# The first half of x on SyncE's DMA queue, in contiguous rows, in a decoder layer on eight cores

### What does this kernel compute?

```python
def reference(x, c, w_ada, b_ada, w_in, ...):          # x (1, 8192, 2048) float32
    mod = (silu(c) @ w_ada + b_ada)[:, None, :]         # w_ada (2048, 6144)
    shift, scale, gate = jnp.split(mod, 3, axis=-1)
    h = x * (1.0 + scale) + shift
    proj = h @ w_in                                     # w_in (2048, 5632)
    q, k, v, g_attn, glu_a, glu_b, g_conv = jnp.split(proj, SPLIT_POINTS, axis=-1)
    y_attn = banded_sink_attention(q, k, v, rel_bias, sinks) * silu(g_attn)
    y_conv = conformer_conv(glu_a, glu_b, ...) * silu(g_conv)
    y = jnp.concatenate([y_attn, y_conv], axis=-1) @ w_out
    return layer_norm(ALPHA * x + gate * y, ln_g, ln_b)
```

### Which lines change?

x comes as two arrays, laid out by the host so that each partition's part of a transfer is one contiguous row: `xa` (2 x 544 values) for transfers 0 to 7, `xb` (2 x 608) for 8 to 15. They are written contiguously to `xst` too. Transfers 0 to 7 are asked for by SyncE right after its four constants, 8 to 15 by GpSimd as before. The two halves have semaphores of their own. GpSimd's order of the other transfers stays.

```diff
-    xT_d = dram("xT", [128, KC, TT])
+    xa_d = dram("xa", [8, 128, 2 * 544])
+    xb_d = dram("xb", [8, 128, 2 * XW])
...
+    def x_landed(n):
+        alike = [m for m in range(n + 1) if m % NXS == n % NXS and (m < 8) == (n < 8)]
+        return (d_xa if n < 8 else d_xb)[n % NXS], 16 * len(alike)
+
     def x_wait(e, n):
-        e.wait_ge(d_x[n % NXS], 16 * (n // NXS + 1))
+        e.wait_ge(*x_landed(n))
+
+    def x_load(e, n):
+        x_d, w = (xa_d, 544) if n < 8 else (xb_d, XW)
+        if n >= NXS:
+            e.wait_ge(s_h, 2 * (n - NXS) + 2)
+            x_wait(e, n - NXS)
+        e.dma_start(out=A(xst[n % NXS], 0, [[1, 2 * w]]), in_=x_d.ap()[n % 8, :, :]).then_inc(x_landed(n)[0], 16)
...
             e.dma_start(out=oht[:, :], in_=oh_d.ap()).then_inc(d_oh, 16)
+            for n in range(8):
+                x_load(e, n)
             e.wait_ge(s_ebv, 1)
...
-            def x_load(n):
-                tg, p = n // 8, n % 8
-                lo, w = (col(-32), 544) if tg == 0 else (col(512), XW)
-                if n >= NXS:
-                    e.wait_ge(s_h, 2 * (n - NXS) + 2)
-                    e.wait_ge(d_x[n % NXS], 16 * (n // NXS))
-                e.dma_start(out=xst[n % NXS][:, :, 0:w], in_=xT_d.ap()[:, 2 * p:2 * p + 2, lo:lo + w]
-                            ).then_inc(d_x[n % NXS], 16)
...
             ada_load(0)
-            x_load(0)
             ada_load(1)
             ada_load(2)
-            x_load(1)
             ada_load(3)
             ada_load(4)
-            x_load(2)
...
                 ada_load(2 * p)
-                x_load(p)
...
             for n in range(8, 16):
-                x_load(n)
+                x_load(e, n)
...
-                e.activation(out=hT[:, kc, lo:lo + w], in_=xst[n % NXS][:, kc % 2, 0:w], func=AF.Identity,
+                e.activation(out=hT[:, kc, lo:lo + w], in_=A(xst[n % NXS], (kc % 2) * w, [[1, w]]), func=AF.Identity,
```

More of the change, by code:

```diff
@@ L580, in build @@
         d_res = [sem("d_res%d" % i) for i in range(NRES)]
-        d_x = [sem("d_x%d" % i) for i in range(NXS)]
+        d_xa = [sem("d_xa%d" % i) for i in range(NXS)]
+        d_xb = [sem("d_xb%d" % i) for i in range(NXS)]
         d_wb = [sem("d_wb%d" % i) for i in range(NWB)]
@@ L1522, in make_in_maps @@
         m = dict(shared)
-        m.update(xT=xT, xs=np.ascontiguousarray(x2[s0:s0 + T]), cpack=cpi)
+        xa = np.ascontiguousarray(xT[:, :, 608:].reshape(128, 8, 2 * 544).transpose(1, 0, 2))
+        xb = np.ascontiguousarray(xT[:, :, :XW].reshape(128, 8, 2 * XW).transpose(1, 0, 2))
+        m.update(xa=xa, xb=xb, xs=np.ascontiguousarray(x2[s0:s0 + T]), cpack=cpi)
         maps.append(m)
```

### Where does the old version spend its time?

One profiled execution on the slowest core, in us unless ns is written; L12 is line 12 of the kernel. 1 busy time (PEld: TensorE's weight loads), 2 busy tenths in 40 slices (PEclk: granted clock), 3 DMA queues, 4 the chain that ended last, 5 costly groups with the idle time before them and its releaser, 6 DMA issues.

```text
span 666.0 us, 11574 instructions; the slowest of 8 cores (660.4 to 666.0 us)
## 1 busy us (share of the span) xinstructions
PE 531.5 (80%) x3698; PEld 268.8 (40%) x3752; DVE 477.2 (72%) x811; ACT 310.7 (47%) x694; POOL 53.2 (8%) x94
## 2 busy tenths in 40 slices
PE   1111101579999999999999999999998999999992
PEld 1111101234544447644455554544443444444441
DVE  1000000059999989999999899999999658948886
ACT  1111111118312158652999997999959216102211
POOL 2211113001000000000000000000021000000000
PEclk9999999969999989999999999999998999999998
DMA  8999999998944584334525987357549982171523
GB/s 137 178 183 183 181 185 186 183 252 211 164 81 89 79 147 93 65 61 77 111 49 95 155 155 128 64 93 117 110 65 155 161 287 93 64 252 64 197 120 126
DMA packets 19195, 89.84 MB, mean 135 GB/s; under 512 B 2208, under 2 KB 2368, under 8 KB 12352
## 3 DMA queue, kind: packets, MB, share of 16 engines
q0 software_dynamic: 13440, 75.54, 60.3%
q1 hardware_dynamic: 5696, 13.57, 6.1%
HBM read 139.06 MB, written 8.79 MB: 222 GB/s over the span
## 4 chain that ended last, share of the span: by engine, by line
PE 59%; DMA 21%; issue 8%; ACT 5%; DVE 5%; DVEq 0%; SPq 0%; POOL 0%; ACTq 0%; POOLq 0%
PE psf L749 35%; PE psf L934 17%; DMA wb<-wada 13%; DMA wres<-wslabs 4%; DVE vT L1265 3%; DMA wb<-wslabs 2%; PE psf L800 2%; DMA oht<-onehot 2%; PE psf L866 1%; PE psf L906 1%; ACT P L1058 1%; PE psf L854 1%; ACT Pb L1068 1%; ACT L1058 1%; PE psf L878 1%
## 5 line engine op out<-in xcount | busy, mean ns | idle before, releaser
L749 PE MATMUL psf<-hT,wb 128*128 128x512 bf16 (+1 forms) x1309 | 259.3, 351 | 5.0 <-ACT sgcT L1011 1.2
L1265 DVE SCALAR_TENSOR_TENSOR vT<-uT,cpk,vT 128x512 f32<-128x512 f32 x300 | 206.6, 745 | 3.1 <-ACT vT L1033 1.0
L749 PEld LDWEIGHTS psf<-hT,wb 128*128 128x128 bf16 x1344 | 115.0, 98 | 132.9 <-issue 6.8
L749 PE MATMUL psf<-chl,wb 128*128 128x2 bf16 x768 | 23.4, 164 | 96.3 <-DMA wb<-wada 96.3
L1170 DVE COPY mtmp<-psf 128x2 f32<-128x2 f32 x16 | 2.6, 160 | 118.8 <-PE psf L749 118.8
L969 ACT ACTIVATE hT<-xst,modT,s1T 128x544 bf16<-128x544 f32 (+1 forms) x32 | 26.3, 861 | 107.7 <-DVE s1T L1175 63.7
L749 PEld LDWEIGHTS psf<-chl,wb 128*128 128x128 bf16 x768 | 22.2, 101 | 100.3 <-issue 99.1
L934 PE MATMUL psf<-woutb,yTa 128*128 128x512 bf16 x251 | 60.5, 379 | 0.6 <-DVE sgcT L1326 0.3
L934 PE MATMUL psf<-woutb,sgcT 128*128 128x512 bf16 x251 | 60.7, 379 | 0.3
L1058 ACT ACTIVATE P<-psf,nm 128x161 f32<-128x161 f32 x128 | 48.6, 395 | 4.8 <-DVE nm L1273 4.2
L1068 ACT ACTIVATE Pb<-P,rden 128x160 bf16<-128x160 f32 x128 | 44.1, 421 | 1.1 <-PE psf L866 1.0
(11 more groups left out here) (147 smaller groups left out, 641.4 us busy)
## 6 DMA issues: line engine op xcount, KB each, us to landing
wb<-wada POOLq DMA_DIRECT2D x24, 1024.0 KB, 19.3
wb<-wslabs POOLq DMA_DIRECT2D x19, 1024.0 KB, 11.6
woutb<-wout POOLq DMA_DIRECT2D x16, 512.0 KB, 15.8
vT<-xs SPq DMA_DIRECT2D x7, 1024.0 KB, 11.1
out<-vT POOLq DMA_DIRECT2D x6, 1024.0 KB, 4.7
xst<-xT POOLq DMA_DIRECT2D x8, 608.0 KB, 35.9
xst<-xT POOLq DMA_DIRECT2D x8, 544.0 KB, 21.6
wres<-wslabs POOLq DMA_DIRECT2D x2, 1024.0 KB, 31.1
```

Source lines behind the costliest of these rows:

```text
L749: ins = e.matmul(out, lhsT=l, rhs=r, start=(i == 0), stop=(i == len(pairs) - 1))
L1265: e.scalar_tensor_tensor(out=acc[:, lo:lo + n], in0=ub[:, 2 + j + lo:2 + j + lo + n], scalar=cpk[:, C_CW + r * 31 + j:C_CW + r * 31 + j + ...
```

### How fast was the old version?

| | before |
|---|---|
| time, median of 3 runs | 668.95 us (667.33 to 669.69) |
| profiled execution | 667.56 us, span of its slowest core 666.0 us |
| spans of the eight cores | 660.4 to 666.0 us |
| TensorE / VectorE / ScalarE / GpSimd busy | 80% / 72% / 47% / 8% |
| chain that ended last | TensorE 59%, DMA 21%, issue 8% |
| in that chain: `wb<-wada`, `wres<-wslabs` | 13%, 4% |

### Did it help?

Run time went down by 0.51%.

The changed kernel took 665.89 us (median of 8 runs) against 668.73 us for the kernel before (median of 8 on the same chip). The ratio is 0.9949, 95% interval 0.9935 to 0.9964: 0.5% or about 3.4 us faster. Three of the eight runs of the changed kernel (691.92 to 756.99 us) had one die at a lower clock; the ratio leaves them out, and the median of the other five is 665.54 us.

A forecast was written before the change was run, and what follows sets the result against it. The prediction took the kernel to be bound by transfers where the change acts, until the first resident slab lands. Longer rows for x's first half were to save 1.8 us: 668.95 - 1.8, about 667.1 us, range 663.0 to 670.5.

The forecast's parts named there:

- within 0.3%: Outcome case for the whole kernel: the time changes by no more than 0.3% either way; chance 0.45.
- faster by over 0.3%: Outcome case for the whole kernel: the time falls by more than 0.3%; chance 0.40.
- transfers bound the stretch, and the end moves with the slab: Until the first resident slab lands (140.1 us), TensorE waits for transfers; then it is dense, so the end moves as much.
- the sum stays: Up to 140 us: first two or three weight chunks land later, later ones earlier; the total to 140 us is the same.
- the second half's rows give little: Second half of x: in longer rows it lands before its use and gives little.
- the stage ends when its bytes have been moved: Before the dense products: DMA engines always busy (share 1.01), no byte removed, so the queue holding the bytes does not matter.
- what longer rows save: First half of x, 4.46 MB in 13.5 us: longer rows save 10 to 15%, slab lands 1.3 to 2 us earlier.
- The stretch at 333 GB/s: Second half of x, rows of 2,432 bytes: moved at 333 GB/s against 325 to 335 elsewhere, so short rows cost little.
- the term that was in the sum: Longer rows for the first half of x, before the slab lands: 1.8 us taken off the total time.
- The strongest way to slower: Weight chunks: both queues alternate, chunk buffers run dry, slab lands 3 us later, 672 us; slower at all had chance 0.15.

### Why was the prediction right or wrong?

**The main cause.** The kernel became 0.51% faster (ratio 0.9949, 0.9935 to 0.9964) because the first half of x is laid out and read in one contiguous row of 4,352 bytes per partition and transfer instead of two of 2,176. With that alone, every transfer still on GpSimd's queue in the old order and the second half of x in short rows, the kernel took 664.32 us, ratio 0.9938 (0.9926 to 0.9951). With contiguous rows for the second half alone the ratio was 0.9991 (0.9979 to 1.0003), with SyncE's queue and the early request but short rows 0.9993 (0.9979 to 1.0008). The short rows drove the 16 DMA engines apart. Each of them brings a part of every transfer and marks it when it is done. When the first resident slab was due, the piece of w_in on which the dense products wait, its 16 marks lay 10.2 us apart, and TensorE waits for the last. After the change they lie 4.1 us apart, with the first half's rows alone 4.8 us. The last mark moved from 139.8 to 135.5 us, and the rest of the span is as long as before (524.3 and 524.7 us).

**Direction and size.** The forecast was 667.1 us, 1.8 us faster, in a range of 663.0 to 670.5. Faster was right and the time lies in the range; the size was about half of the measured 3.4 us. The forecast itself (0.27%) lay in the case "within 0.3%", which had the highest chance, 0.45; what came was the case "faster by over 0.3%", with 0.40. That 1.8 us came so near is in part luck, as two errors below show.

**Right: transfers bound the stretch, and the end moves with the slab.** The slab landed 4.3 us earlier (mean of the cores), and the mean span fell by 3.9 us. TensorE is dense from there on.

**Right in the outcome: the queue and the early request bring no gain of their own that shows.** The prediction said that x is asked for at about 2 us, that the first two or three weight chunks land later and the later ones earlier, and that the sum stays. Six of the eight pieces were asked for at 2.9 to 6.9 us, the last two only at 25.3 and 41.5 us, when a staging buffer was free. So more chunks were late than was said: chunks 3 to 11 landed 1.1 to 6.1 us later, and only the last three clearly earlier, by 1.9 to 5.0 us (means of the cores). On the slowest core the link that waited for a chunk until 58.9 us now waits until 64.9 us, the last chunk is used at 129.7 instead of 133.7 us. SyncE's queue with short rows left the time where it was (ratio 0.9993); the rows with the first half of x asked for early on GpSimd's queue reached 0.9947 without SyncE. What asking early may add to the rows is smaller than these times resolve: the slab landed at 135.5 and 135.9 us in the two kernels with rows and early requests, at 136.2 to 136.8 us in the three with rows and late ones.

**Right: the second half's rows give little** (with them alone the ratio was 0.9991).

**Wrong: "the stage ends when its bytes have been moved".** That was the failed step. It treats the 16 DMA engines as one pipe. The slab is complete when the last engine has moved its part, and those that are done early do not help: they run on into later transfers, which is why the DMA share stays full and hides it. Before, 44.1 MB had been read when the slab was complete, of which 42.2 MB were needed; after, 42.9 MB. The 1.2 MB less are about 3.6 us at 323 GB/s (an estimate), most of the 4.3 us by which the slab came earlier.

**Mis-sized in passing: what longer rows save.** It was estimated at 10 to 15% of the time of x; measured, an x packet fell from 272 to 224 ns, 18%. (The stretch at 333 GB/s from which the prediction took that short rows cost little could not show it: 0.2 of its 1.3 MB are the bias table, and with long rows the same stretch has 314 GB/s.) Per DMA engine that is 64 packets x 48 ns = 3.1 us. But the packets of the weights grew from 783 to 798 ns, 144 x 15 ns = 2.2 us per engine, so 0.9 us is left, and the mean of the 16 marks indeed moved by 0.8 us. The likely reading is that the engines share a rate of about 323 GB/s, so that a gap that one leaves is taken by the others: the quickest quarter of the 16 KB packets take 624 to 625 ns, 26 GB/s, which would be 420 GB/s for 16 engines, and all together read 322 to 324. Had the engines been in step before, shorter packets would have brought under 1 us, half of the forecast. So there are two errors, one in each direction: the term that was in the sum was about twice too large, and a larger one, about 3.5 us of spread, was not in it.

**The strongest way to slower** (x and the first chunks disturb each other so that the slab lands 3 us later) did not come about in the change. A part of it shows with short rows on SyncE's queue, asked for early: the engines read 317 GB/s instead of 322 and the mean of the slab's marks came 2.1 us later, which ate up most of what the smaller spread between first and last mark (6.9 instead of 10.2 us) gave.

**Open.** Which DMA engines fall behind, and why short rows slow some more than others: the trace does not name the engine of a packet. Nor do the runs separate what the new layout changes at once. There is one row instead of two, it is written to the staging buffer in one stretch, and it lies elsewhere in memory: the old rows start at byte 2,432 of a row of 4,608 bytes, and 73,728 bytes lie between one partition's and the next, while the new ones lie end to end. The second half, whose old rows start at byte 0, is a hint that the number of rows is not all of it: its packets became only 7% shorter (261 to 243 ns), those of the first half 26% (272 to 202 ns), though in other company. Long rows in the old place would tell. Rows for both halves alone had 0.9967 (0.9952 to 0.9981), rows for the first half alone 0.9938; the slabs landed 0.5 us apart (136.7 and 136.2 us), and the rest of this difference lies behind the slab (525.0 against 523.6 us) and stays open; the two ran on different chips, each against the kernel before on its own. The rows of the second half alone did not make that part longer (523.3 us).

### What carries over to other kernels?

A full DMA share says that engines are busy, not that they work on the transfer that is waited for: compare the bytes read when a transfer completes with the bytes that had to be there, and the first of its 16 marks with the last. Try a layout of the inputs in which a partition's part of a transfer is one contiguous row, first of all for transfers that share a queue with large ones which something waits for. A compute engine for which a small transfer comes last time after time (here ScalarE, seven times) can be a sign of engines that have come apart; the wait that is put down to it (44.0 us) is not its price, as the piece came at most 1.6 us after the other thing that was waited for.

### What did the runs show of the hardware that was not expected?

- The 16 engines can be 10.2 us apart after 140 us of loads on one queue. Across each piece of x in two rows per partition the spread rose by 0.3 to 2.2 us; between two weight chunks with nothing between them it stayed or fell by up to 1.7 us.
- One contiguous row in place of two shortened the packets of the first half of x on GpSimd's queue from 272 to between 202 and 211 ns (three kernels), although both kinds count as one packet of 4,352 bytes per partition there. On SyncE's queue the two rows are two packets of 144 ns each (mean), and one contiguous row is one of 224 to 228 ns.
- With x in packets of 2,176 bytes on a second queue, the rate of the whole stretch was 317 instead of 322 GB/s.
